# The samples' attention in pieces of two lots of pages

**Profile.** How to read it: one execution, slowest core, us unless ns; L and a number is a source line. 1 busy time by engine, 2 the same in 40 slices (tenths; PEclk the granted TensorE clock), 3 DMA queues, 4 the chain that set the end, 5 groups by cost and what they waited for, 6 DMA issues and landing times.

```text
span 2441.9 us, 44518 instructions
## 1 busy us (share of the span) xinstructions
PE 2403.0 (98%) x17208; PEld 2296.9 (94%) x17208; DVE 1409.0 (58%) x2094; ACT 918.5 (38%) x1274; POOL 310.5 (13%) x625
## 2 busy tenths in 40 slices
PE   8999999999999999999999999999999999999997
PEld 7978999999999889888899999999999999999997
DVE  5534558889987454434445654666653346666433
ACT  5333443343343344434333344333333333333332
POOL 1134210000002322233300011000000000000000
PEclk9999999999999999999999999999999999999999
DMA  6447455555657988889775544444445544444553
GB/s 229 141 128 216 158 157 177 178 171 175 215 172 257 307 289 274 294 281 317 233 256 188 187 163 147 148 148 152 150 145 148 150 152 151 152 147 150 149 150 110
DMA packets 174371, 458.62 MB, mean 188 GB/s; under 512 B 24971, under 2 KB 74491, under 8 KB 174033
## 3 DMA queue, kind: packets, MB, share of 16 engines
q1 hardware_dynamic: 141040, 372.31, 47.3%
q0 software_dynamic: 26064, 75.60, 9.5%
q10 hardware_dynamic: 7056, 7.88, 0.9%
HBM read 425.20 MB, written 27.52 MB: 185 GB/s over the span
## 4 chain that ended last, share of the span: by engine, by line
PE 92%; DMA 2%; DVE 2%; issue 2%; ACT 1%; POOLq 0%; POOL 0%; SPq 0%; DVEq 0%; ACTq 0%
PE ps L767 84%; PE ps L989 1%; PE ps L1030 1%; DMA vpg<-in_cache_b_v 1%; PE ps L839 1%; PE ps L848 1%; ACT w_hi L1071 1%; DMA vpg<-in_cache_a_v 1%; PE ps L1012 0%; DMA strip<-rr_scr 0%; PE ps L960 0%; DMA xT<-in_x 0%; POOLq L669 0%; PE ps L952 0%; PE ps L903 0%
## 5 line engine op out<-in xcount | busy, mean ns | idle before, releaser
L1318 DVE TENSOR_TENSOR w_lo<-w_raw,w_hi 128x1024 fp32r<-128x1024 f32 (+1 forms) x622 | 750.8, 1207 | 818.9 <-ACT w_hi L1071 816.3
L767 PE MATMUL ps<-h_hi,w_hi 128*128 128x320 f32 x3696 | 1161.1, 314 | 14.6 <-DVE w_lo L1318 11.3
L767 PE MATMUL ps<-h_hi,w_lo 128*128 128x320 f32 x3696 | 1143.6, 309 | 0.0
L767 PE MATMUL ps<-h_lo,w_hi 128*128 128x320 f32 x3696 | 1143.3, 309 | 0.0
L1071 ACT ACTIVATE w_hi<-w_raw 128x1024 fp32r<-128x1024 f32 (+1 forms) x622 | 647.6, 1042 | 819.6 <-PE ps L767 803.0
L767 PEld LDWEIGHTS ps<-h_hi,w_hi 128*128 128x128 f32 x3696 | 695.3, 188 | 57.3 <-issue 51.1
L767 PEld LDWEIGHTS ps<-h_lo,w_hi 128*128 128x128 f32 x3696 | 695.7, 188 | 0.4
L767 PEld LDWEIGHTS ps<-h_hi,w_lo 128*128 128x128 f32 x3696 | 695.1, 188 | 0.0
L767 PE MATMUL ps<-y_hi,w_hi 128*128 128x320 f32 x688 | 212.8, 309 | 1.5 <-DVE yt L1390 1.5
L767 PE MATMUL ps<-y_hi,w_lo 128*128 128x320 f32 x688 | 212.6, 309 | 0.0
L767 PE MATMUL ps<-y_lo,w_hi 128*128 128x320 f32 x688 | 212.6, 309 | 0.0
(11 more groups left out here) (319 smaller groups left out, 2025.4 us busy)
## 6 DMA issues: line engine op xcount, KB each, us to landing
w_raw<-in_w_in SPq DMA_DIRECT2D x258, 512.0 KB, 4.8
w_raw<-in_ffn_up SPq DMA_DIRECT2D x86, 512.0 KB, 3.9
w_raw<-in_ffn_gate SPq DMA_DIRECT2D x86, 512.0 KB, 3.7
w_raw<-in_ffn_down SPq DMA_DIRECT2D x80, 448.0 KB, 3.4
kpg<-in_cache_b_k SPq DMA_DIRECT2D x128, 128.0 KB, 4.3
vpg<-in_cache_b_v POOLq DMA_DIRECT2D x128, 128.0 KB, 5.0
kpg<-in_cache_a_k SPq DMA_DIRECT2D x128, 128.0 KB, 4.2
vpg<-in_cache_a_v POOLq DMA_DIRECT2D x128, 128.0 KB, 4.8
```

The source lines that it names most:

```text
L767: mm = mmul(bank[q][:, 0:T], wp[:, s, cols], xp[:, x.k0 + k, :], start=(x.first and k == 0 and t == 0), stop=(x.last and k == x.nk - 1 and ...
L1318: tt(w_lo[:, s, 0:n], w_raw[:, s, 0:n], w_hi[:, s, 0:n].bitcast(F32), ALU.subtract).then_inc(w_lo_done, 1)
```

**Starting point.**

- time, median of 3 runs: 2447.0 us (2444.39 to 2447.51)
- profiled execution: its time / its span: 2443.6 us / 2441.9 us
- TensorE busy: 2403.0 us (98%)
- VectorE / ScalarE / GpSimd busy: 1409.0 / 918.5 / 310.5 us
- TensorE in the samples' attention, 790 to 1231 us: busy 434.84 of 441.00 us, granted clock 1.00
- DMA engines in that stretch: busy share 0.86, 282 GB/s
- TensorE's waits for value pages in that stretch: a: 2 waits, 1.9 us; b: 3 waits, 1.4 us
- a value transfer of 128 KB, issue to landing (top-k attention): 2.4 / 4.8 / 14.1 us (min / median / max)

**Reference program.**

```python
# one step of a hybrid decoder; two request groups share the weights:
# a prompt of 256 tokens and 8 samples of 8 tokens, each with 2048 cached tokens in 16 pages of 128
DEC_BATCH = 8; DEC_SEQ = 8; PAST_LEN = 2048; PAGE_SIZE = 128; DH = 128   # 8 query heads, 2 key/value heads
def trunk_layer(x, q_pos, past, ...):
    h = rmsnorm(x, norm_mix)
    z = h @ w_in
    qa, ka, va, qi, ki, wi, qb_, kb_, vb_, qc, kc, vc, gc, gates = jnp.split(z, cuts, axis=-1)
    ...
    o_a = dsa_attention(qa, ka_all, va_all, qi, ki_all, wi, q_pos, rel_bias[:, :H_A])   # best 256 keys of each query
    o_b = moba_attention(qb_, kb_all, vb_all, q_pos, rel_bias[:, H_A:])                 # best 3 blocks of 256 keys, and the own
    o_c, s_new = retention(rotary(qc, q_pos), rotary(kc, q_pos) * (DK_C ** -0.5), vc, s0)
    ...
    m = (jax.nn.sigmoid(g_a) * (o_a @ w_pa) + jax.nn.sigmoid(g_b) * (o_b @ w_pb)
         + jax.nn.sigmoid(g_c) * (o_c @ w_pc))
    x = x + m @ w_out
    f, c_new = conv_ffn(rmsnorm(x, norm_ffn), cprev, ffn_up, ffn_gate, conv_w, conv_b, ffn_down)
    return x + f, ...

# in both attentions, once the keys are chosen:
    p = jax.nn.softmax(logits, axis=-1)
    o = jnp.einsum('bqhs,bqhsd->bqhd', p, vals)
```

**Change tried.** The four pieces of logits become two, each with two lots of keys, followed by two and by four dense units. The five pieces of transposes and products with the values become three: two groups of transposes and one unit; two groups of transposes, the values of j=0 and 1 and two units; the values of j=2 and 3 and two units. A sample still has 12 units. ScalarE and VectorE move their copies and their units to match.

```diff
@@ -976,46 +976,53 @@
             def sample(x):
                 mx, p = pair_of(x)
                 pe.wait_ge(ot_evac, x)
-                for c in range(4):
-                    lot = 4 * x + c
-                    pe.wait_ge(k_in[lot % K_LOTS], 128 * (lot // K_LOTS + 1))
-
-                    if x:
-                        pe.wait_ge(pT_even, 2 * x)
-                        pe.wait_ge(pT_odd, 3 * x)
-                    for s in range(2):
-                        for g in range(2):
-                            rows = slice(64 * s + 32 * g, 64 * s + 32 * g + 32)
-                            mm = mmul(bank[2 + c][rows, :], flat(qd[mx][:, 2 * p + s, g * GRP:(g + 1) * GRP, :]),
-                                      kpg[:, lot % K_LOTS, s, :, g, :], start=True, stop=True)
+                for two in range(2):
+                    for c in (2 * two, 2 * two + 1):
+                        lot = 4 * x + c
+                        pe.wait_ge(k_in[lot % K_LOTS], 128 * (lot // K_LOTS + 1))
+
+                        if x:
+                            pe.wait_ge(pT_even, 2 * x)
+                            pe.wait_ge(pT_odd, 3 * x)
+                        for s in range(2):
+                            for g in range(2):
+                                rows = slice(64 * s + 32 * g, 64 * s + 32 * g + 32)
+                                mm = mmul(bank[2 + c][rows, :], flat(qd[mx][:, 2 * p + s, g * GRP:(g + 1) * GRP, :]),
+                                          kpg[:, lot % K_LOTS, s, :, g, :], start=True, stop=True)
+                        if mx == 1 and c < 3:
+                            mm.then_inc(lg_ps, 1)
+                    if two == 1:
+
+                        for s in range(2):
+                            for g in range(2):
+                                rows = slice(64 * s + 32 * g, 64 * s + 32 * g + 32)
+                                mm = mmul(bank[6][rows, 0:P], flat(qd[mx][:, 2 * p + s, g * GRP:(g + 1) * GRP, :]),
+                                          flat(kvd[mx][:, 0:HKV, :]), start=True, stop=True)
                     if mx == 0:
-                        mm = mmul(bank[2 + c], ecur[:, p, :], m16[:, c * 512:(c + 1) * 512], start=False, stop=True,
-                                  skip_group_check=True)
-                    if c < 3:
-                        mm.then_inc(lg_ps, 1)
-                        dense(1)
-
-                for s in range(2):
-                    for g in range(2):
-                        rows = slice(64 * s + 32 * g, 64 * s + 32 * g + 32)
-                        mm = mmul(bank[6][rows, 0:P], flat(qd[mx][:, 2 * p + s, g * GRP:(g + 1) * GRP, :]),
-                                  flat(kvd[mx][:, 0:HKV, :]), start=True, stop=True)
-                if mx == 0:
-                    mm = mmul(bank[6][:, 0:P], ecur[:, p, :], m16[:, PAST:L].unsqueeze(1).to_broadcast([NS, 2 * NB, TS]),
-                              start=False, stop=True, skip_group_check=True)
+                        for c in (2 * two, 2 * two + 1):
+                            mm = mmul(bank[2 + c], ecur[:, p, :], m16[:, c * 512:(c + 1) * 512], start=False, stop=True,
+                                      skip_group_check=True)
+                            if c < 3:
+                                mm.then_inc(lg_ps, 1)
+                        if two == 1:
+                            mm = mmul(bank[6][:, 0:P], ecur[:, p, :],
+                                      m16[:, PAST:L].unsqueeze(1).to_broadcast([NS, 2 * NB, TS]),
+                                      start=False, stop=True, skip_group_check=True)
+                    if two == 0:
+                        dense(2)
                 mm.then_inc(lg_ps, 1)
-                dense(3)
+                dense(4)
                 pe.wait_ge(ex_done, x + 1)
-                for c in range(5):
-                    if c < 4:
-                        for j in range(4):
-                            mm = turn(bank[2 + c][:, j * P:(j + 1) * P], pr[:, (4 * c + j) * P:(4 * c + j + 1) * P],
-                                      ident[:, :])
-                        mm.then_inc(t_ps, 1)
-                    if c == 3:
+                for two in range(3):
+                    for c in (2 * two, 2 * two + 1):
+                        if c < 4:
+                            for j in range(4):
+                                mm = turn(bank[2 + c][:, j * P:(j + 1) * P], pr[:, (4 * c + j) * P:(4 * c + j + 1) * P],
+                                          ident[:, :])
+                            mm.then_inc(t_ps, 1)
+                    if two == 1:
                         turn(bank[6][:, P:2 * P], pn[:, :], ident[:, :]).then_inc(t_ps, 1)
-                    if c >= 1:
-                        j = c - 1
+                    for j in (2 * two - 2, 2 * two - 1) if two else ():
                         if j % 2:
                             pe.wait_ge(pT_odd, 3 * x + j // 2 + 1)
                         else:
@@ -1032,11 +1039,11 @@
                                               start=(j == 0 and i == 0), stop=False, skip_group_check=True)
                             if i % 2:
                                 mm.then_inc(v_used, 1)
-                    if c == 4:
+                    if two == 2:
                         pe.wait_ge(pT_odd, 3 * x + 3)
                         mmul(bank[7][:, 0:P], pTn[:, :], vnd[mx][:, :], start=False, stop=True, skip_group_check=True)\
                             .then_inc(av_done, 1)
-                    dense(1)
+                    dense((1, 2, 2)[two])
                 pe.wait_ge(on_done, x + 1)
                 turn(bank[7][:, P:2 * P], pr[:, 0:P], ident[:, :]).then_inc(ot_ps, 1)
                 dense(1)
@@ -1276,12 +1283,12 @@
                     fn(pn[:, :], bank[6][:, 0:P], ACT.Exp, bias=stS[:, 1, 8:9], accum_out=stS[:, 2, 8:9])\
                         .then_inc(ex_done, 1)
                 dense(2)
-                for c in range(5):
-                    if c == 0 or c == 2:
-                        act.wait_ge(t_ps, 5 * x + c + 1)
-                        act.wait_ge(v_used, 8 * x + 2 * max(c - 1, 0))
-                        fn(flat(pT[:, 0, :, :]), bank[2 + c], ACT.Copy).then_inc(pT_even, 1)
+                for c in (0, 2):
+                    act.wait_ge(t_ps, 5 * x + c + 1)
+                    act.wait_ge(v_used, 8 * x + c)
+                    fn(flat(pT[:, 0, :, :]), bank[2 + c], ACT.Copy).then_inc(pT_even, 1)
                     dense(1)
+                dense(3)
                 act.wait_ge(ot_ps, x + 1)
                 fn(od[mx][:, :, 2 * p * TS:(2 * p + 2) * TS].rearrange("p h (b q) -> p b h q", q=TS),
                    bank[7][:, P:2 * P].rearrange("p (b h q) -> p b h q", b=2, h=H), ACT.Copy).then_inc(ot_evac, 1)
@@ -1662,8 +1669,8 @@
                         V(ins)
                         reduce(top[:, 8:9], bank[6][:, 0:P], AX_X, ALU.max)
                     V(reduce(top[:, 2 * c:2 * c + 2], two, AX_X, ALU.max))
-                    if c < 3:
-                        dense(1)
+                    if c == 1:
+                        dense(2)
                 if mx == 1:
 
                     gate = stS[:, 3, :]
@@ -1679,25 +1686,25 @@
                     ts(bias[:, 8:9], top[:, 9:10], -1.0, None, ALU.mult).then_inc(mx_done, 1)
                 else:
                     ts(bias[:, 0:1], top[:, 9:10], -1.0, None, ALU.mult).then_inc(mx_done, 1)
-                dense(3)
+                dense(4)
                 dve.wait_ge(ex_done, x + 1)
                 if mx == 1:
                     V(reduce(total[:, 9:10], total[:, 0:9], AX_X, ALU.add))
                 else:
                     V(tt(total[:, 9:10], total[:, 0:1], total[:, 8:9], ALU.add))
                 V(nc.vector.reciprocal(total[:, 10:11], total[:, 9:10]))
-                for c in range(5):
-                    if c == 1 or c == 3:
-                        dve.wait_ge(t_ps, 5 * x + c + 1)
-                        dve.wait_ge(v_used, 8 * x + 2 * (c - 1))
-                        copy(flat(pT[:, 1, :, :]), bank[2 + c]).then_inc(pT_odd, 1)
+                for c in (1, 3):
+                    dve.wait_ge(t_ps, 5 * x + c + 1)
+                    dve.wait_ge(v_used, 8 * x + (4 if c == 3 else 0))
+                    copy(flat(pT[:, 1, :, :]), bank[2 + c]).then_inc(pT_odd, 1)
                     if c == 3:
                         dve.wait_ge(t_ps, 5 * x + 5)
                         copy(pTn[:, :], bank[6][:, P:2 * P]).then_inc(pT_odd, 1)
                     dense(1)
+                dense(2)
                 dve.wait_ge(av_done, x + 1)
                 ts(pr[:, 0:P], bank[7][:, 0:P], total[:, 10:11], None, ALU.mult).then_inc(on_done, 1)
-                dense(1)
+                dense(2)
 
             dense(S0 - at)
             for x in range(2 * NPAIR):
```

**Outcome.** New time over old: 1.0156, so slower.

| | before | after |
|---|---|---|
| time, median | 2445.7 us | 2481.8 us |
| ratio, 95% interval | | 1.0156 (1.0144 to 1.0168) |
| span of the profiled execution | 2441.9 us | 2479.4 us |
| mean granted TensorE clock | 0.997 | 0.988 |
| TensorE's waits for value pages | 3.3 us, 5 waits | 36.1 us, 13 waits |

What follows compares the result with a forecast made beforehand. TensorE was taken as the bound in the samples' attention, busy 434.8 of 441 us. From 2447 us, 6 us of trips off and 34 us of value waits (37 less 3.3 already waited) on gave 2475 us, range 2461 to 2486.

Steps and rivals of the forecast that it cites:

- The late values: In each sample's attention TensorE waits up to 5.4 us for the last two value lots, taken as 4.6; 37 us total.
- The trips: TensorE's switches from dense matmuls into attention and back: 32 fewer at 0.19 us each, 6 us saved.
- Softmax and the transposed copies: In the samples' attention, these get as much dense work to hide behind as before; no time entered in the sum.

**Why the prediction was right in sign and range, and where it missed.**

The kernel became 36 us slower, from 2445.7 to 2481.8 us; 2475 us was forecast, in a range of 2461 to 2486. The main cause is that the changed order wants the last two value lots of each sample (two of eight, in a ring of six) before they can be there: with these lots left out the changed kernel took 2430.3 us, 51.5 us less, and with all transfers kept but the last values used one dense unit later it took 2447.5 us.

**The late values: right.** The forecast counted from the release of the first ring slot to the arrival of the last page (15.8 us in the trace before) and from the release to the use (10.4 us in the new order), and found up to 5.4 us of waiting a sample. It lowered this to 4.6 us because not every sample had waited before, without working the 4.6 out, and so came to 37 us. The trace after shows 15.65 us to the arrival; TensorE reached the last lot 11.2 us after the release, 0.8 us of it a wait for the lot ahead, so 10.4 us; and it waited 36.1 us in all: 4.5 to 5.4 us in each of six samples, 2.4 and 3.2 us in the last two. The mean is 4.5 us; that the lowered figure met it so closely is partly luck. The supply of the last page is set by GpSimd, which starts a transfer of 128 KB every 1.18 us on average, eight in a row, and by the landing, 6.0 us for the last (72.40 to 78.42). By the fit in the Trainium skill, "DMA: Bandwidth & Descriptors" (Anatomy of one DMA — SWDGE (gpsimd) path), a transfer of 131,072 bytes would take an estimated 2.0 + 0.3 = 2.3 us. That is near the fastest in these traces (2.1 and 2.4 us), while the median is 4.4 to 4.9 us with the DMA engines 80 to 90% busy, so the measured value decides.

**The low clock: left out.** The sum counted a wait as the time of the wait alone. Behind the waits of seven samples the granted clock averaged 0.50 to 0.67 over some 4.8 us, and while it was at the lower level dense matmuls came every 0.27 us instead of 0.15 us. Of the 51.5 us that the late lots cost, 15 us are not waiting. Seven extra matmuls in the place of each wait made the kernel 8.2 us faster, 2473.6 against 2481.8 us, though they added more work (26 us) than they took waiting away (24 us): 11 us of clock came back by the median, 14 us by the profiled execution.

**The trips: right in sign, half the size.** The forecast took 0.19 us for each of 32 trips from dense work into attention and back, 6 us. The kernel without the two late lots shows 11 us (14.6 us less than before, of which 3.3 us were waits), 0.35 us a trip. The forecast read only the two edges of a trip with the dense units and took the matmuls inside as unchanged; joined pieces also run closer inside: 16 logit matmul records took 1.92 us where twice eight took 2.12 us. In the top-k samples the change also puts the mask's products of two lots next to each other: from the last dense matmul to the next one, two trips of 1.55 us became one of 2.63 us, while in the block attention, which has no mask product there, two of 1.23 us became one of 2.09 us: 0.47 against 0.37 us less.

**Softmax and the transposed copies: held.** The forecast was that they would have as much dense work to hide behind as before, and TensorE waited for neither in the changed kernel.

The sum as the runs have it: 33 us more waiting, 11 to 15 us of low clock, 11 us gained on trips, together 33 to 37 us; measured 36 us. The 15 us and the 11 us of trips come from the same kernel, so the upper end fits by construction; the 11 us of clock, from the kernel with the extra matmuls, are measured apart from it. The two missed terms pulled in opposite directions, so the total lay closer than its parts.

**What to carry to other kernels.**

When small pieces of work are joined, count for each ring buffer the time from the release of a slot to the use of what is loaded into it, in the new order: here one dense unit (3.5 us) between two pieces decided over 34 us. Where TensorE is the bound and a wait of some microseconds can't be avoided, price the lower clock behind it as well; here it added a third or more to the waits (11 to 15 us on 36 us). A change with a gain and a new wait can be split: joining the logits alone gained 3.3 us, and with the two late lots left out, which also moves fewer bytes, the gain of fewer trips was 11 us.

**What the runs showed of the hardware that was not expected.**

Waits of about the same length had different ends. With the extra matmuls in the place of the wait, a wait of 2.63 us was followed by no slow dense matmul and one of 2.49 us by eleven; with the last values one unit later, a wait of 2.15 us was followed by a granted clock of 1.00 and one of 1.86 us by 0.74. What decides this for a single wait stays open; no run here tried it.
